# Hybrid decoder layer on eight cores: two modulation products moved to a later stage, and the merge's first products joined to the list of filler blocks

### What is the reference?

```python
def reference(...):                          # x (4, 4096, 1024) f32, c (4, 1024)
    mod = silu(c) @ w_ada + b_ada            # (4, 6144): sh1, sc1, gt1, sh2, sc2, gt2
    h = rmsnorm(x, g_norm_mix) * (1 + sc1) + sh1
    proj = h @ w_in + b_in                   # xin, bg, cg, q, k, v, o, ig, fg, gate_c, gate_m
    y_conv = bg * causal_dwconv(cg * xin, conv_mix_w)       # 3 taps
    p_conv = y_conv @ w_proj_conv
    hm = mlstm_chunkwise(q, k, v, ig, fg)    # 4 heads, chunks of 128, a carried 128x256 state a head
    p_mlstm = (sigmoid(o) * rmsnorm(hm, mlstm_head_g)) @ w_proj_mlstm
    z = sigmoid(gate_c) * p_conv + sigmoid(gate_m) * p_mlstm
    x = x + gt1 * (z @ w_out)
    h = rmsnorm(x, g_norm_ffn) * (1 + sc2) + sh2
    a, gt = split(h @ w_up)                  # 2 x 2816
    x = x + gt2 * ((silu(causal_dwconv(a, conv_ffn_w)) * gt) @ w_down)
    return rmsnorm(x, g_final)
```

### What was edited?

The products for gt2 (columns 10 and 11) leave the filler list of the memory steps and are made in the up projection of the first pass, behind its units 6 and 10. The loads of the bias rows are put into a function of their own: row 4 is asked for before the list begins, each second row as soon as the addition that read the first has been issued, and the rows for gt2 have a second place, `badabc2`. The generators `merge_conv(0)` and `merge_gate(0)` are appended to the filler list, behind `unit_b(7)`, in both passes; `nblk`, which places the parts of the memory steps, counts 78 blocks instead of 80 in the first pass and is unchanged (48) in the second, so it does not count the appended ones. The merge's loads of weights, functions and resources are moved up with it, and nothing else of the merge changes its order.

```diff
         sg_t = [at("F", i * 2080, [128, NTP], BF16) for i in range(2)]
         zc_t = [at("F", 4160 + i * 4160, [128, NTP]) for i in range(2)]
         badabc = at("F", 18688, [128, 512])
+        badabc2 = at("E", 6144, [128, 512])
         act_t = ([at("B", j * 2080, [128, NTP], BF16) for j in range(8)] + [at("C", j * 2080, [128, NTP], BF16) for j in range(8)]
                  + [at("F", j * 2080, [128, NTP], BF16) for j in range(6)])
         as_t = [at("F", 12480 + i * 4168, [128, NTP + 2]) for i in range(2)]
@@ -434,10 +435,12 @@
 
         r_bada = Res("badabc")
 
-        def ada_bcast(n, dst, r_dst, half):
+        def load_bada(n, badabc, r_bada):
+            row0 = n % 2 * 512 + (0 if n < 6 else 1024)
+            S.dma("sp", badabc, badar_d[:, row0:row0 + 512].partition_broadcast(128), writes=[r_bada])
+
+        def ada_bcast(n, dst, r_dst, half, badabc=badabc, r_bada=r_bada):
             si = load_w("ada", n * T)
-            row0 = half * 512 + (0 if n < 6 else 1024)
-            S.dma("sp", badabc, badar_d[:, row0:row0 + 512].partition_broadcast(128), writes=[r_bada])
             b = next_bank()
             for k in range(8):
                 S.op("pe", lambda e: e.matmul(psum[:, b, :], lhsT=scolbc[:, k, :], rhs=wslot[si][:, k, :], start=(k == 0), stop=(k == 7)),
@@ -445,6 +448,8 @@
             S.op("dve", lambda e: e.tensor_tensor(out=dst[:, half * 512:(half + 1) * 512], in0=psum[:, b, :], in1=badabc, op=ALU.add),
                  reads=[r_bank[b], r_bada], writes=[r_dst])
             free_w(si)
+            if half == 0:
+                load_bada(n + 1, badabc, r_bada)
 
         def gain(dst, r_dst, sc0, g0):
             S.op("dve", lambda e: e.scalar_tensor_tensor(out=dst[:], in0=modc[:, sc0:sc0 + 8], scalar=1.0, in1=pcol[:, g0:g0 + 8],
@@ -1099,20 +1104,81 @@
             def unit_ada(n):
                 if n in (4, 5):
                     ada_bcast(n, gt1bc, r_gt1, n - 4)
-                elif n in (10, 11):
-                    ada_bcast(n, gt2bc, r_gt2, n - 10)
                 else:
                     ada_cols(n)
                 if n == 9:
                     gain(G2, r_G2, 32, PC_GFFN)
                 yield
...
+            def merge_conv(j):
+                sg, zc, r_s, r_c = sg_t[j % 2], zc_t[j % 2], r_sg[j % 2], r_zc[j % 2]
+                if j == 0:
+                    S.reuse(r_sg + r_zc, [r_xs, r_u, r_t3] + r_sgf)
+                if j % 4 == 0:
+                    for nm, src, o in (("gc", "in", IN_GC), ("pc", "pc", 0), ("gm", "in", IN_GM), ("pm", "pm", 0)):
+                        mt[nm] = load_w(src, o + (j // 4) * T)
+
+                def ev_pc(b, t0, n):
+                    S.op("dve", lambda e: e.tensor_tensor(out=zc[:, t0:t0 + n], in0=psum[:, b, 0:n], in1=sg[:, t0:t0 + n], op=ALU.mult),
+                         reads=[r_bank[b], r_s], writes=[r_c])
+                yield from proj_blocks(mt["gc"], (j % 4) * 128, hT, rd_h, tbs, merge_ev_g(j, 32))
+                yield from proj_blocks(mt["pc"], (j % 4) * 128, ycT, lambda k, t0, n: [r_yc[k]], tbs, ev_pc)
+                if j % 4 == 3:
+                    free_w(mt["gc"], mt["pc"])
+                if j == 7:
+                    ask_res(6, 8)
...
+            def merge_gate(j):
+                yield from proj_blocks(mt["gm"], (j % 4) * 128, hT, rd_h, tbs, merge_ev_g(j, 40))
...
+            def merge_mem(j):
...
+                proj(mt["pm"], (j % 4) * 128, sgoT, lambda k, t0, n: [r_hm[c] for c in hit(chunks, t0, n)], tbs, ev_pm)
+                if j % 4 == 3:
+                    free_w(mt["gm"], mt["pm"])
+
             S.reuse([r_bada], hooks["F"])
+            if first:
+                load_bada(4, badabc, r_bada)
             units = [unit_x(0), unit_c(0)]
             for j in range(1, 8):
-                units += [unit_x(j), unit_b(j - 1)] + ([unit_ada(j + 3)] if first else []) + [unit_c(j)]
-            units += ([unit_ada(11)] if first else []) + [unit_b(7)]
-            nblk = 24 * len(tbs) + (8 if first else 0)
+                units += [unit_x(j), unit_b(j - 1)] + ([unit_ada(j + 3)] if first and j < 7 else []) + [unit_c(j)]
+            units += [unit_b(7)]
+            units += [merge_conv(0), merge_gate(0)]
+            nblk = 24 * len(tbs) + (6 if first else 0)
             blocks = itertools.chain(*units)
 
@@ -1137,12 +1203,9 @@
-            r_sg, r_zc = RL("sg", 2), RL("zc", 2)
-            S.reuse(r_sg + r_zc, [r_xs, r_u, r_t3] + r_Sm + r_Xs + r_sgf)
...
-            for fn, j in [(merge_conv, 0), (merge_gate, 0), (merge_conv, 1), (merge_mem, 0), (merge_gate, 1), (merge_mem, 1)]:
-                fn(j)
+
+            drain(merge_conv(1))
+            merge_mem(0)
+            drain(merge_gate(1))
+            merge_mem(1)
             for j in range(2, 8):
-                merge_conv(j)
-                merge_gate(j)
+                drain(merge_conv(j))
+                drain(merge_gate(j))
                 merge_mem(j)
 
 
...
-            r_as, r_tf = RL("as", 2), RL("tf", 2)
+            r_as, r_tf, r_bada2 = RL("as", 2), RL("tf", 2), Res("badabc2")
...
@@ -1356,6 +1365,9 @@
                     up_a_conv(1)
                     continue
                 if j == 1:
+                    if first:
+                        S.reuse([r_bada2], r_yc)
+                        load_bada(10, badabc2, r_bada2)
                     up_g(0, si_g, tbs)
                     prev = 1
                     continue
@@ -1366,6 +1378,9 @@
                 up_g(j - 1, gsl[(j - 1) // 4][1], tbs)
                 if (j - 1) % 4 == 3:
                     free_w(gsl[(j - 1) // 4][1])
+                if first and j in (6, 10):
+                    i = (j - 6) // 4
+                    ada_bcast(10 + i, gt2bc, r_gt2, i, badabc2, r_bada2)
                 if j in (17, 19, 21):
                     dn_tile(0)
             up_g(NFF - 1, gsl[(NFF - 1) // 4][1], tbs)
@@ -1417,7 +1432,7 @@
             for jb in jobs:
                 jb()
             S.reuse(r_x1, out_done)
-            hooks["out"] = {"B": r_act[0:8], "C": r_act[8:16], "F": r_act[16:22] + r_as + r_xdn, "D": r_x1 + r_tf + r_xdn, "E": r_x1 + r_tf + r_xdn}
+            hooks["out"] = {"B": r_act[0:8], "C": r_act[8:16], "F": r_act[16:22] + r_as + r_xdn, "D": r_x1 + r_tf + r_xdn, "E": r_x1 + r_tf + r_xdn + [r_bada2]}
 
         sml = [sb(f"sml{i}", [128, 12]) for i in range(2)]
 
```

More of the change, by code:

```diff
@@ L1108, in unit_ada, with drain, merge_ev_g, f @@
                 yield
+            def drain(*gens):
+                gens = list(gens)
+                while gens:
+                    for g_ in list(gens):
+                        try:
+                            next(g_)
+                        except StopIteration:
+                            gens.remove(g_)
+            r_sg, r_zc = RL("sg", 2), RL("zc", 2)
+            si_w = []
+            mt = {}
+            def merge_ev_g(j, col):
+                def f(b, t0, n):
+                    S.op("act", lambda e: e.activation(out=sg_t[j % 2][:, t0:t0 + n], in_=psum[:, b, 0:n], func=AF.Sigmoid,
+                                                       bias=pcol[:, PC_B + col + j:PC_B + col + j + 1]),
+                         reads=[r_bank[b], r_pc], writes=[r_sg[j % 2]])
+                return f
@@ new lines, in merge_gate @@
+            def merge_gate(j):
+                yield from proj_blocks(mt["gm"], (j % 4) * 128, hT, rd_h, tbs, merge_ev_g(j, 40))
+                if j in (6, 7):
+                    i = j - 6
+                    si_w.append(load_w("out", i * T))
+                    S.op("dve", lambda e: e.tensor_tensor(out=wslot[si_w[i]][:], in0=wslot[si_w[i]][:],
+                                                          in1=gt1bc[:, i * 512:(i + 1) * 512].rearrange("p (o n) -> p o n", o=1).to_broadcast([128, 8, 512]),
+                                                          op=ALU.mult), reads=[r_wslot[si_w[i]], r_gt1], writes=[r_wslot[si_w[i]]])
@@ new lines, in merge_mem, with ev_pm @@
+            def merge_mem(j):
+                sg, zc, r_s, r_c = sg_t[j % 2], zc_t[j % 2], r_sg[j % 2], r_zc[j % 2]
+                def ev_pm(b, t0, n):
+                    S.op("dve", lambda e: e.tensor_tensor(out=sg[:, t0:t0 + n], in0=psum[:, b, 0:n], in1=sg[:, t0:t0 + n], op=ALU.mult),
+                         reads=[r_bank[b], r_s], writes=[r_s])
+                    S.op("dve", lambda e: e.tensor_tensor(out=zT[:, j, t0:t0 + n], in0=sg[:, t0:t0 + n], in1=zc[:, t0:t0 + n], op=ALU.add),
+                         reads=[r_s, r_c], writes=[r_z[j][tbi(t0, n)[0]]])
+                proj(mt["pm"], (j % 4) * 128, sgoT, lambda k, t0, n: [r_hm[c] for c in hit(chunks, t0, n)], tbs, ev_pm)
+                if j % 4 == 3:
+                    free_w(mt["gm"], mt["pm"])
@@ L1144, in run_stage @@
                 S.reuse(r_z[j], [r for h in range(4) for r in r_q[h] + r_k[h]])
-            si_w = []
             r_x1 = RL("x1_", nch)
@@ L1162, in run_stage @@
             ask_res(0, 6)
```

### Where does the old version spend its time?

How to read it: one execution, slowest core, us unless ns; L and a number is a source line. 1 busy time by engine, 2 the same in 40 slices (tenths; PEclk the granted TensorE clock), 3 DMA queues, 4 the chain that set the end, 5 groups by cost and what they waited for, 6 DMA issues and landing times.

```text
span 1339.8 us, 21446 instructions; the slowest of 8 cores (1330.5 to 1339.8 us)
## 1 busy us (share of the span) xinstructions
PE 1258.8 (94%) x7694; PEld 689.0 (51%) x7694; DVE 679.4 (51%) x1241; ACT 533.3 (40%) x1069; POOL 86.1 (6%) x165
## 2 busy tenths in 40 slices
PE   1878999999899999999999999899999999999997
PEld 1445455666556655666654444445544444444443
DVE  1463342577733356666655423478632465655534
ACT  2554113765422235444443331566421255544212
POOL 3100000000100000000000000000000000000000
PEclk9998999999989999999999999999999999999999
DMA  8987025378684375334274673323627274432502
GB/s 140 163 206 122 0 40 94 54 114 135 104 188 64 63 146 107 64 63 80 40 182 75 159 145 63 64 32 64 134 56 126 44 139 77 88 64 41 101 16 110
DMA packets 35287, 126.19 MB, mean 94 GB/s; under 512 B 2796, under 2 KB 3052, under 8 KB 35184
## 3 DMA queue, kind: packets, MB, share of 16 engines
q0 software_dynamic: 27248, 97.93, 43.4%
q1 hardware_dynamic: 7936, 26.90, 5.8%
HBM read 214.34 MB, written 8.39 MB: 166 GB/s over the span
## 4 chain that ended last, share of the span: by engine, by line
PE 84%; DMA 6%; DVE 4%; issue 3%; ACT 2%; POOL 0%; DVEq 0%; ACTq 0%; SPq 0%; POOLq 0%
PE psum L548 56%; PE psum L1384 11%; PE psum L1231 4%; PE psum L890 4%; DMA arena<-xin 4%; PE psum L1500 2%; DVE arena L1079 1%; PE psum L507 1%; DMA xt<-xin 1%; DMA arena<-bada_row 1%; PE psum L753 1%; PE psum L952 1%; ACT sqj L458 1%; PE psum L954 0%; PE psum L963 0%
## 5 line engine op out<-in xcount | busy, mean ns | idle before, releaser
L548 PE MATMUL psum<-arena,wslot 128*128 128x512 bf16 (+1 forms) x4640 | 830.1, 338 | 7.7 <-DVE arena L1016 5.0
L548 PEld LDWEIGHTS psum<-arena,wslot 128*128 128x128 bf16 x4640 | 451.2, 98 | 356.8 <-issue 19.5
L1305 DVE SCALAR_TENSOR_TENSOR arena<-arena,pcol_t 128x1028 f32<-128x1028 f32 (+1 forms) x88 | 113.2, 1287 | 93.0 <-ACT arena L1302 88.5
L1384 PE MATMUL psum<-wslot,arena 128*128 128x512 bf16 x704 | 152.8, 379 | 1.7 <-ACT arena L528 1.7
L1167 ACT ACTIVATE arena<-psum,pcol_t 128x512 bf16<-128x512 f32 (+1 forms) x80 | 47.8, 603 | 162.6 <-PE psum L548 161.5
L1384 PEld LDWEIGHTS psum<-wslot,arena 128*128 128x128 bf16 x704 | 68.8, 98 | 84.0 <-issue 1.9
L1307 ACT ACTIVATE arena<-arena 128x1028 f32<-128x1028 f32 (+1 forms) x44 | 46.6, 1059 | 121.0 <-DVE arena L1305 121.0
L458 ACT ACTIVATE sqj<-arena 128x1024 bf16<-128x1024 f32 x40 | 42.2, 1055 | 93.2 <-DVE arena L1387 53.1
L1179 DVE TENSOR_TENSOR arena<-psum,arena 128x512 f32<-128x512 f32 (+1 forms) x40 | 23.4, 585 | 83.0 <-PE psum L548 82.1
L1231 PE MATMUL psum<-wslot,arena 128*128 128x512 bf16 (+1 forms) x272 | 60.3, 379 | 0.2 <-DVE arena L532 0.2
L890 PE MATMUL psum<-wslot,arena 128*128 128x512 bf16 (+1 forms) x272 | 59.3, 379 | 0.0
(11 more groups left out here) (201 smaller groups left out, 1095.9 us busy)
## 6 DMA issues: line engine op xcount, KB each, us to landing
wslot<-w_in POOLq DMA_DIRECT2D x32, 1024.0 KB, 11.9
arena<-xin SPq DMA_DIRECT2D x25, 512.0 KB, 16.4
wslot<-w_ada POOLq DMA_DIRECT2D x12, 1024.0 KB, 15.0
wslot<-w_up_a POOLq DMA_DIRECT2D x10, 1024.0 KB, 9.5
wslot<-w_up_g POOLq DMA_DIRECT2D x10, 1024.0 KB, 11.6
wslot<-w_down POOLq DMA_DIRECT2D x8, 1024.0 KB, 9.1
y<-arena SPq DMA_DIRECT2D x15, 512.0 KB, 2.7
wslot<-w_proj_conv POOLq DMA_DIRECT2D x4, 1024.0 KB, 13.9
```

The source lines that it names most:

```text
L548: S.op("pe", lambda e: e.matmul(psum[:, b, 0:n], lhsT=wv[:, k, wcol0:wcol0 + 128], rhs=src[:, k, t0:t0 + n], start=(k == 0), stop=(k == 7) ...
L1305: S.op("dve", lambda e: e.scalar_tensor_tensor(out=t3[:, T0:NT], in0=a_s[:, s_ + T0:s_ + NT], scalar=pcol[:, cw + s_:cw + s_ + 1], in1=t3[ ...
L1384: S.op("pe", lambda e: e.matmul(psum[:, b, :], lhsT=act_t[jj][:, t0:t0 + 128], rhs=wv[:, jj % 8, :], start=(jj == 0), stop=(jj == NFF - 1) ...
```

### How long did it take before?

| what | value |
|---|---|
| median of 3 runs | 1341.28 us (1341.21 to 1413.05) |
| the profiled execution's own time | 1341.2 us |
| its span, slowest core (2); all cores | 1339.8 us; 1330.5 to 1339.8 us |
| TensorE busy | 1258.8 us, 94% of the span |
| VectorE, ScalarE busy | 679.4 us (51%), 533.3 us (40%) |
| chain that ended last | TensorE 84%, DMA 6%, VectorE 4%, issue 3%, ScalarE 2% |
| of it, the wait for a bias row (`bada_row`) | DMA, 1% |

### What was predicted before the run?

TensorE was taken to set the time nearly everywhere. Pause -5.0, additions +0.5, low clock -1.5 and loss in the steps +1.0 sum to -5.0 us, from 1341.3 to 1336.3 us, range 1332 to 1341.

### Faster or slower?

Change in run time: -0.47%.

The changed kernel takes 0.9953 of the time before (95% interval 0.9939 to 0.9968), 6.3 us less, about 1335 us, where 1336.3 us and a range of 1332 to 1341 us were forecast. In three of its six runs, as in three of six of the kernel before, some cores were granted a lower clock and the time was longer (1360.5 to 1477.8 us); the ratio leaves these out, and they alone put the median of all six, 1348.19 us (1354.78 us before), above that range. The profiled execution took 1334.74 us.

The account below looks back on a forecast made before the run.

Parts of the forecast that it names:

- the late bias row makes the pause, so without it the merge's first block follows at once and 5.0 us go: End of first pass's memory steps: VectorE's wait for the last gate column's bias row delays TensorE; removing it saves 5.0 us.
- 1.5 us of low clock go with the pause: Behind the pause before the first pass's merge: TensorE's clock of 0.53 for 5 us mostly goes, counted as 1.5 us saved.
- The gate products only move: 3.8 us arrive in the up projection, and 1.0 us is lost in the steps: First pass: up projection gains 3.8 us, memory steps give up as many, less 1 us lost to longer waits for VectorE.
- 0.5 us stays for the additions of the b blocks: Before the first pass's merge: these additions still queue behind the last convolution's taps, leaving 0.5 us of the pause.
- The way to the other side: Strongest counter-case: steps wait 3.8 us for VectorE, low clock there costs 2.3, pause only halves (2.5 us): about 1345 us.

### Why the size came out near, and which step failed

**The main cause.** At the end of the first pass's memory steps TensorE stood 3.0 to 5.0 us on the eight cores (mean 4.0) before the first block of the merge, and ran at half clock behind it for 3 to 7 us on seven of them. The change takes away both. The pause was a wait for a bank of PSUM: the list of filler blocks before it had 80 entries in a rotation of four banks, the merge's first block came to bank 4, and there the last memory step's product waited to be emptied by a VectorE that was late with a bias row. Shown by the bank alone: with the merge's first block sent to bank 6 and nothing else changed, the row as late as before, the pause fell to 0 to 1.0 us, and the stretch of steps and merge from 240.2 to 234.1 us. With the bias rows alone ahead, 1.8 to 2.0 us of pause stayed and the stretch took 237.5 us. The changed kernel, at 232.5 us, removes it in three ways at once: the row comes in time, the appended blocks stay in banks 0 to 3, and a list of 78 leaves the rotation two banks further, so that even with the merge behind the steps again two blocks come before bank 4 and the pause is 0.3 us.

**The step that failed: "the late bias row makes the pause, so without it the merge's first block follows at once and 5.0 us go".** The forecast did say that TensorE stood for a bank, but it took the whole wait as a chain from the row, and did not ask why a block whose inputs were all there should need that bank. The row was 2.0 us of the pause in the mean, and the pause was 4.0; 5.0 was the slowest core. With the four rows asked for ahead and nothing moved, 1.8 to 2.0 us were still there on every core; with another bank and the row as late as before, nearly nothing was. The Trainium skill, page "PSUM — Partial Sum Buffer", section "PSUM bank collisions raise a hardware error", has as its rule to guard PSUM with semaphores by bank and quadrant of partitions, or by bank as the simple version. This kernel guards by bank, and the trace agrees that a block waits for the whole bank, 3.0 to 5.0 us here, and not for anything it reads.

**"1.5 us of low clock go with the pause."** Right, a little small. On the eight cores the granted clock was at the lower level (1.2 GHz instead of 2.4) for 0 to 6.8 us from 366 to 369 us on, 4.3 us in the mean, which at half speed lose 2.1 us; after the change it was there on none. With only the merge's blocks appended it fell on exactly the three cores whose pauses were longest (3.4 to 3.8 us). The Trainium skill, page "TensorE: Matmul & The Clock Gate", section "What's actually happening", says that the clock follows how busy TensorE has recently been; the trace agrees, with a pause ahead of each of these drops. The pause alone does not settle it: one core of the kernel before stood 3.5 us and kept the full clock.

**"The gate products only move: 3.8 us arrive in the up projection, and 1.0 us is lost in the steps."** Right in kind and near in size, though not by waits alone. 3.5 us arrived. In the steps, TensorE's waits for VectorE and ScalarE grew from 8.4 us on every core to 8.7 us on two and 9.0 us on six, so 0.3 to 0.6 us were lost to waits. The rest came as low clock: 3.4 us of it stood inside the steps on four cores before and on all eight after, which loses 0.85 us more in the mean. This goes with the move of the products: the two kernels traced without them in the steps have such a stretch on 16 of 16 cores, the six with them on 22 of 48. With the products put back into the steps the kernel took 0.9968 of the time before, against 0.9953 for the change in another set of runs, with intervals that overlap; by stretches it is 3.0 us in one place against 3.5 in the other.

**"0.5 us stays for the additions of the b blocks."** Nothing stayed: the merge's blocks do not hang on them while a bank is free.

**The sum.** Forecast -5.0 us, measured -6.3. By means of the cores, steps and merge fall 8.1 us: 4.0 of pause, 2.1 of low clock behind it, 3.5 of moved products, less 0.85 of clock elsewhere and 0.3 to 0.6 of waits, which makes 8.2 to 8.5. Then 3.5 come back in the up units and 1.1 between these and the second pass, and the mean span falls 3.5 us. These 1.1 us are low clock too, 3.8 us of it in the mean of the cores against 1.7 before, and no run here shows why. The forecast left out that the metric is the slowest of eight: it took the pause of the slowest core, 5.0 us, and other terms as for all of them, so that its sum came near the measured number is in part luck. The slowest core's span fell 6.5 us where the mean fell 3.5. Before, the cores differed by 5.3 us in this stretch, because the pause went with the arrival of a load and the clock behind it, and because of the low stretch in the steps on four of them; after, they differed by 0.2 us. Over 17 runs of the kernel before the slowest core stood 3.3 us over the mean, over 3 of the changed one, from another set, 2.1. With the rows ahead, the products moved and the merge behind the steps again (4 runs, same set as the 17) it was 2.1 too: there the mean fell 3.9 us and the slowest core 5.1, so about 1.2 us came from the cores drawing together. For the change itself three runs are too few to say.

**The way to the other side** did not come: the steps did not wait longer by more than 0.6 us, and the low clock at the pause went away, though some came back earlier in the steps (0.85 us). In the second pass the appended blocks brought nothing, as forecast.

### What carries over to other kernels?

When an engine waits for another whose result it does not read, look at the buffer or bank that it shares with it: counting where a rotation stands at that place costs nothing. One line that sent the merge's first block to a free bank took 6.1 us off a stretch of 240, against 7.7 us for moving products, loads and blocks. A change to the length of any list that rotates banks moves every later block to another bank, so it can make or remove such a wait in a place that the change does not name: the same line made a wait of 1.2 us in the second pass, and the whole kernel gained 2.9 us by it (1336.9 against 1339.8 us, two runs each). And where the metric is the slowest core, a wait that varies from core to core costs more than its mean.

### What was not expected of the hardware?

The same broadcast load of a 2 KB row, issued at the same place on all cores, held VectorE for between 0.6 and 3.8 us in the kernel with only the blocks appended. This made most of the spread of the cores there, 7.8 us (234.7 to 242.5 us), since the longest pauses also drew the low clock behind them: the same eight matmuls took 1.89 us on one core and 3.57 us on another.
